# Differential attention with the transposes and the value product one round nearer to the scores

### What does this kernel compute?

```python
def block(q_blk):
    scores = jnp.einsum('bqhcd,bkhcd->bhcqk', q_blk, k, preferred_element_type=jnp.float32)
    p = jax.nn.softmax(scores, axis=-1)
    attn = (p[:, :, 0] - lam * p[:, :, 1]).astype(v.dtype)
    return jnp.einsum('bhqk,bkhe->bqhe', attn, v)
...
o = rms_norm(o, subln_gain) * (1.0 - lam_init)
return o.reshape(b, s, D_MODEL) @ w_o
```

### What was edited?

In TensorE's program the transposes of an item move from round n+3 to round n+2 and its value product from round n+4 to round n+3; the loop has one round less, and the first transposes of the normed result move with it. Within a round the order stays: scores, transposes, product.

```diff
-                for n in range(NI + 4):
+                for n in range(NI + 3):
                     if n < NI:
                         hh, t = n // NT, n % NT
                         if n >= 2:
...
-                    if 3 <= n <= NI + 2:
-                        i = n - 3
+                    if 2 <= n <= NI + 1:
+                        i = n - 2
                         pe.wait_ge(at_a, i + 1)
                         if i >= 2:
                             pe.wait_ge(at_c, i - 1)
...
-                    if n == NI + 3:
+                    if n == NI + 2:
                         o_turned(0)
-                    if n >= 4:
-                        i = n - 4
+                    if n >= 3:
+                        i = n - 3
                         pe.wait_ge(at_c, i + 1)
                         if i >= 2:
                             pe.wait_ge(at_o, i - 1)
```

### What did one profiled run look like?

The page is one execution under the profiler, slowest core; times in us unless marked ns, Lnnn a source line. Parts: engine busy times, 40 slices in busy tenths (PEclk is TensorE's granted clock), DMA queues, the critical chain, the costliest instruction groups (busy, mean ns, idle before and its releaser), DMA issues.

```text
span 1869.3 us, 25467 instructions
## 1 busy us (share of the span) xinstructions
PE 1788.6 (96%) x9314; PEld 1439.4 (77%) x9314; DVE 1298.9 (69%) x2395; ACT 780.1 (42%) x1273; POOL 48.2 (3%) x39
## 2 busy tenths in 40 slices
PE   7999999999999992999999999999999999999998
PEld 6886688888888862888888788779755778888886
DVE  4868967767886669536655686448899976677465
ACT  5237954422342372424321332244687343333211
POOL 0000000000000000000000000000043100000000
PEclk9999999999999995999999999999999999999999
DMA  7320022444554489433444676224111223223532
GB/s 212 102 90 23 1 70 97 143 148 150 172 156 153 141 254 139 149 100 136 147 146 147 202 231 226 79 68 125 35 35 46 68 80 103 98 90 101 180 102 68
DMA packets 99927, 224.98 MB, mean 120 GB/s; under 512 B 19296, under 2 KB 48608, under 8 KB 99824
## 3 DMA queue, kind: packets, MB, share of 16 engines
q1 hardware_dynamic: 53520, 166.81, 28.8%
q10 hardware_dynamic: 46304, 56.77, 9.8%
HBM read 202.68 MB, written 20.87 MB: 120 GB/s over the span
## 4 chain that ended last, share of the span: by engine, by line
PE 89%; DVE 8%; ACT 1%; issue 1%; ACTq 0%; DVEq 0%
PE PS L444 26%; PE PS L445 26%; PE PS L446 26%; PE PS L634 2%; DVE ST L2125 1%; PE PS L1020 1%; PE PS L659 1%; PE PS L994 1%; DVE Sst L2129 1%; DVE Sst L2132 1%; PE PS L647 1%; PE PS L1028 1%; PE PS L558 1%; PE PS L504 1%; PE PS L1021 1%; PE PS L779 1%
## 5 line engine op out<-in xcount | busy, mean ns | idle before, releaser
L1643 DVE TENSOR_TENSOR WL<-raw,WH 128x1024 fp32r<-128x1024 f32 x228 | 279.7, 1232 | 275.9 <-ACT WH L1115 266.5
L1115 ACT CAST WH<-raw 128x1024 fp32r<-128x1024 f32 x228 | 237.3, 1046 | 489.5 <-PE PS L446 410.2
L444 PE MATMUL PS<-XH,WH 128*128 128x512 f32 x928 | 366.3, 395 | 4.5 <-DVE XL L1677 4.3
L446 PE MATMUL PS<-XH,WL 128*128 128x512 f32 x928 | 362.8, 391 | 0.0
L445 PE MATMUL PS<-XL,WH 128*128 128x512 f32 x928 | 362.6, 391 | 0.0
L444 PE MATMUL PS<-WH,AH 128*128 128x512 f32 x688 | 269.6, 392 | 0.0
L446 PE MATMUL PS<-WH,AL 128*128 128x512 f32 x688 | 267.9, 389 | 0.0
L445 PE MATMUL PS<-WL,AH 128*128 128x512 f32 x688 | 267.7, 389 | 0.0
L444 PE MATMUL PS<-WH,XH 128*128 128x512 f32 (+2 forms) x512 | 197.7, 386 | 11.6 <-DVE XL L1713 10.6
L444 PEld LDWEIGHTS PS<-XH,WH 128*128 128x128 f32 x928 | 175.0, 189 | 43.1 <-DVE XL L1677 4.9
L446 PEld LDWEIGHTS PS<-XH,WL 128*128 128x128 f32 x928 | 175.0, 189 | 37.2
(11 more groups left out here) (369 smaller groups left out, 2465.8 us busy)
## 6 DMA issues: line engine op xcount, KB each, us to landing
raw<-units_dram SPq DMA_DIRECT2D x272, 512.0 KB, 3.3
ada_late<-ada_units_dram ACTq DMA_DIRECT2D x48, 512.0 KB, 4.3
wi_scratch<-WIe ACTq DMA_DIRECT2D x16, 512.0 KB, 2.9
ca_scratch<-CAr ACTq DMA_DIRECT2D x32, 256.0 KB, 3.5
WI<-wi_scratch SPq DMA_DIRECT2D x16, 512.0 KB, 8.8
CA<-ca_scratch SPq DMA_DIRECT2D x16, 512.0 KB, 7.0
Tm<-k_scratch SPq DMA_DIRECT2D x8, 512.0 KB, 18.4
bc<-bc_dram ACTq DMA_DIRECT2D x16, 160.0 KB, 2.2
```

What stands on the lines that cost most here:

```text
L444: pe.matmul(o, lh, rh, start=start, stop=False)
L446: return pe.matmul(o, ll, rh, start=False, stop=stop)
L1115: nc.scalar.copy(WH[:, (u + n) % SLOTS], raw[:, s]).then_inc(hi_done, 1)
L1643: v.tensor_tensor(WL[:, s], raw[:, (u + n) % 2], WH[:, s].bitcast(F32), ALU.subtract).then_inc(unit_ready, 1)
```

### What were the times without the change?

| what | before |
| --- | --- |
| time, median of 3 | 1871.24 us (1871.1 to 1871.75) |
| the profiled execution | 1871.1 us, its span 1869.3 us |
| TensorE busy over the span | 1788.6 us (96%) |
| VectorE, ScalarE busy over the span | 1298.9 us (69%), 780.1 us (42%) |
| chain that ended last | PE 89%, DVE 8%, ACT 1% |
| attention loop, first scores to last product | 150.8 to about 238 us of the span |

### What happened to the run time?

New time over old: 1.0073, so slower.

| | before | changed |
| --- | --- | --- |
| time, median of 4 runs each | 1871.49 us (1871.1 to 1877.0) | 1885.18 us (1883.78 to 1887.61) |
| span of the profiled execution | 1869.3 us | 1885.1 us |
| ratio to before, 95% interval | | 1.0073 (1.0056 to 1.0088) |
| loop, start of the first scores to start of the first `w_o` matmul | 89.76 us | 101.71 us |
| the rest of the kernel behind that | 1628.8 us | 1633.1 us |

The change made the kernel slower by 0.73%, 13.7 us. The last three lines are start times taken from the two traces. Of the 15.8 us between the two spans the loop explains 11.95 us; 4.4 us arose behind it, and ahead of it the changed kernel's trace was 0.56 us shorter (first scores at 150.24 instead of 150.80). Over 31 executions of the changed kernel the median was 1886.38 us (1881.63 to 1893.94).

What follows compares the result with a forecast made beforehand. TensorE was taken to set the loop's pace, with no slack on any engine. A two-round cycle through ScalarE's copy loses 0.35 us in each of 28 rounds, 9.8 us in all, giving 1881.0 us, range 1877.5 to 1883.5.

Steps and rivals of the forecast that it cites:

- The cause: Attention loop: value product waits for ScalarE's copy behind a later item's exponentials; 5.78 us per two rounds; slower at 0.93.
- The rounds: Steady attention loop: 2.89 us a round against 2.54, 0.35 us lost in each of 28 rounds, 9.8 us.
- the other five terms: Two-round cycle: maximum to exponentials 1.46, two exponentials 1.53, copy 0.58, to product 0.04, scores to maximum 1.18 us.
- The fill: Loop's first rounds: no price of their own; 0.35 us for each round with a product ahead of scores.
- The drain: Loop's end: already set by ScalarE's copies, so one round less of TensorE's program gives nothing.
- The wait of the transposes: Loop: transposes would start at 194.01, their tile ends near 194.07; costs nothing once rounds are longer.
- Behind the loop: After the attention loop: TensorE is the chain, so the loop's loss of 9.8 us stays.
- The way to the other side: Loop: copy comes in time, rounds stay 2.54 us, drain one round shorter, 1868.7 us; chance of faster 0.02.

### Why was the prediction wrong in its size and right in its cause?

**The cause.** The changed kernel is slower because TensorE's value product, moved one round nearer to its scores, waits for ScalarE's copy of the attention tile, and that copy stands in ScalarE's program behind the two exponentials of a later item. The wait closes a cycle over two rounds: maximum, exponentials, copy, product, scores. It took 5.88 us, 2.94 a round, where TensorE's own work had set 2.54. With only the copy moved ahead of the exponentials, and the changed TensorE program kept, the attention loop took 91.35 us instead of 101.71, against 89.76 before; that shows the cause. With the product put ahead of the transposes, the rounds grew to 3.157 us, against 3.19 worked out from the same cycle. The prediction named this cycle and its direction. The Trainium skill, page "PSUM — Partial Sum Buffer", section "Engine vs sequencer instructions", says that ScalarE's and VectorE's queues are strict FIFO and that matmuls start and complete in program order. The trace agrees: the transposes that the copy reads had ended by 203.81 us, the copy began only at 206.25, right behind the second exponential, and the next scores started only behind the product.

**The rounds: the term that was too small.** The prediction put the cycle at 5.78 us, with 0.99 us for the eight matmuls of the product. That was the distance in a full TensorE. Behind a wait, with scores next, it is 1.09 us (201.00 to 202.09); the other five terms came out within 0.01 us. The trace shows the first weight load losing its head start: it and the first matmul both stand at 201.00, where behind running transposes the load starts 0.11 us ahead (before, 191.86 and 191.97). The Trainium skill, page "TensorE: Matmul & The Clock Gate", section "Part 2: What happens when you issue a matmul" says that under certain conditions weight loads are pulled ahead of matmuls in flight; by that rule, a product that starts into an idle array has no head start, and the trace agrees with its 0.10 us. Matmuls in flight alone were not enough, though: right behind the scores the transposes' first load started together with its matmul (before, both at 191.47). From scores 4 to scores 31 the loop lost 10.4 us, where 0.35 us a round gave 9.5.

**The fill: a term priced like any round.** The prediction let the first product cost 0.35 us too. From scores 0 to scores 4 the changed kernel took 10.70 us against 9.14, so 1.56 us. The first product starts at 159.85, when the copy of item 0 is done behind the exponentials of item 2, and scores 4 stand behind it for the first time. Not all of this is the copy's: ahead of that product the transposes of item 1 wait 0.95 us for their tile `Am`, and with the copy moved ahead of the exponentials the fill was still 0.73 us longer than before. So about 0.83 us hang on the copy and 0.73 us on the transposes' wait. In sum the loop is 11.95 us longer, and the prediction's sum was 9.8.

**The drain.** Said to gain nothing from a round less, as ScalarE's copies set it. From the last scores to the first `w_o` matmul it took 12.04 us before and after; the product waited 0.80 us for the copy in both. Right.

**The wait of the transposes.** Said to cost nothing once rounds are longer. In the changed kernel every second round has its transposes 0.10 us late behind `Am`, inside the 5.88 us that the other cycle sets. Right in the steady rounds, wrong in the fill (0.73 us, above), and not a free thing in general: with the transposes moved alone and the product left, the loop was 3.97 us longer, by a cycle of 2.65 us through the product, the scaled result and `Am`.

**Behind the loop: the step that took the rest.** The prediction held that TensorE is the chain behind the loop, so that the loss of 9.8 us stays as it is, added to the 1871.2 us of three runs. The loss did stay, but the chain leaves TensorE in the state space layer, and what is behind the loop takes a different time from execution to execution of one program. TensorE waits there for matrices that eight loads bring from DRAM: the same kernel before had 68.2 us and then 75.4 us between two fixed points around that wait, and 1628.8 and 1633.4 us behind the loop. Over 19 and 13 runs in later comparisons the kernel before had medians of 1873.44 and 1873.74 us, so the three runs stood at its lower end. From the forecast of 1881.0 us to the measured 1885.18 us are 4.1 us: 2.15 us are the loop's terms, 11.95 us for 9.8, and 2 us this scatter. Neither alone leaves the range of 1877.5 to 1883.5: 1871.2 and 11.95 us make 1883.2 us, and 1873.4 and 9.8 us make 1883.2 us too. Both together, 1873.4 and 11.95 us, make 1885.4 us. A second comparison gave 1886.71 us beside 1873.74 us, ratio 1.0063 (1.0045 to 1.0081), into which 11.95 us (1.0064) fit, as they do into the first interval of 1.0056 to 1.0088. A range has to hold the scatter too, not only the doubt about the terms.

**The way to the other side,** that the copy comes in time and the drain is shorter by a round, needed the copy ahead of the exponentials. With exactly that order the loop was still 1.6 us longer than before, since `Am` comes 0.1 us too late for the transposes in every second round (1.34 us in all) and later still in the fill (0.73 us). The drain gave 0.49 us back, a fifth of the 2.54 us of a round that this way counted on.

### What carries over to other kernels?

In a software pipeline over several in-order engines, list the cycles before moving a stage: from an instruction through the semaphores and through each engine's program order back to itself, divided by the rounds that it spans. The round takes the longest of these and the busiest engine's work, so a stage moved nearer to its producer gains nothing while that engine is full, and costs as soon as one cycle grows past it; where the consumer moves, the producer's place in its own engine's program has to move too. Take the durations for a unit behind a wait from a row behind a wait, and read waits of TensorE by its matmuls, not by its weight loads: the latter showed 25.1 us of waits for the weighted tile in a kernel that lost nearly all of its 11.95 us to another wait, and 22.0 us of idle time in the same place in the kernel before, whose matmuls had none.

### What did the runs show of the hardware?

- Up to the next scores, the product's eight matmuls take 0.99 us behind running transposes and 1.09 us behind a wait: the first weight load has lost its head start. Up to transposes that follow they take 1.00 us behind a wait (205.44 to 206.44, with the product ahead of the transposes in TensorE's round).
- A 128x128 fp32 transpose added to a running row of them costs 0.109 us (three added 0.327 us to a round), less than the 0.148 us that a quarter of the transposes' time on the chain of waits (0.59 us for four) suggests.
- Eight 512 KB loads of `Tm` landed after 18.4 us and after 20.4 us (medians) in two traces of one program, and the kernel's span was 4.6 us longer in the second, while the loop of 89.76 us repeated to 0.01 us.
